# A hybrid encoder step on one core: moving the RWKV front and the dt sums from the mixer's tiles into the projection pass

### Which function is being tuned?

```python
def rwkv7_mix(pb, prev, s0, mu, w0, w_up, a0, a_up, k_k, k_a, r_k, ln_g, ln_b):
    xm = pb + (shifted - pb) * mu
    r, k, v, wl, al = split_last(xm, (D_GROUP, D_GROUP, D_GROUP, RWKV_RANK_W, RWKV_RANK_A))
    decay = jnp.exp(-RWKV_DECAY_SCALE * jax.nn.sigmoid(w0 + jnp.matmul(jnp.tanh(wl), w_up)))
    a = jax.nn.sigmoid(a0 + jnp.matmul(al, a_up))
    kk = hd(k * k_k)
    kk = kk * lax.rsqrt(jnp.sum(kk * kk, axis=-1, keepdims=True) + 1e-12)
    k = k * (1.0 + (a - 1.0) * k_a)
    def step(S, inp):
        r_t, w_t, k_t, v_t, kk_t, a_t = inp
        sa = jnp.einsum('bhvk,bhk->bhv', S, -kk_t)
        S = S * w_t[:, :, None, :] + sa[..., None] * (kk_t * a_t)[:, :, None, :] + v_t[..., None] * k_t[:, :, None, :]
        return S, jnp.einsum('bhvk,bhk->bhv', S, r_t)
    ...
def ssd_scan(x, dt, A, Bm, Cm, h0):
    acs = jnp.cumsum(dt * A, axis=2)
    seg = acs[:, :, :, None, :] - acs[:, :, None, :, :]
    ...
```

### What was edited?

In the projection, items for the RWKV front: each takes one channel tile and one group of 416 tokens, computes the two up matmuls, decays, scan, exponentials and the norm of kk, and stores r̂, κ, k̂, b and rk into new rows of `pc`. The shifted r, k and the low-rank inputs stay in SBUF. Decays at the chunk ends go to a new small tensor `r_ends`. The dt softplus, dt·A and its sums over tokens are made once, at units 3 and 4, and stored as three columns in `dts`. ACT's small loads (33 now) go out three after each root. The small stores (17 now) go out one in every second slot. TensorE's code of the projection is unrolled for 26 units in place of 10.

In the mixer the steps for these go from all engines, and loads bring the finished rows. `load_in` is issued at the end of a tile. HGRN state steps of DVE stand between the steps of the RWKV chunks, the SSD steps between levels of the inverse, and one table holds all of ACT's functions.

```diff
@@ project_pass
+        ago = GROUPS * (u - R_UNIT) + g - 8
+        if ago % 2 == 0 and ago % (4 * GROUPS) < 2 * GROUPS and 0 <= ago < 16 * GROUPS:
+            made += [(name, ago // (4 * GROUPS), ago % (4 * GROUPS) // 2) for name in RWKV_OUTS]
...
+    def rwkv_stages(u, g):
+
+        ago = GROUPS * (u - R_UNIT) + g - 7
+        q, step = ago // (4 * GROUPS), ago % (4 * GROUPS)
+        if 0 <= q < 4 and step < 2 * GROUPS:
+            return [(step % 2, GROUPS * q + step // 2)]
+        return []
...
+                late = GROUPS * (u - last_edge - 1) + g - 2
+                if late % 2 == 0 and 0 <= late < 2 * len(small_stores):
+                    src, dst, made, count, done = small_stores[late // 2]
+                    sync.wait_ge(made, count)
+                    sync.dma_start(dst, src).then_inc(done, 16)
...
-            with act.Fori(0, NT // 2) as i:
-                for j in range(2):
-                    act.wait_ge(normed, 2 * i + 1)
-                    root(2 * i + j, j, 16 * (i + 1), P)
+            for t in range(NT):
+                act.wait_ge(normed, t // 2 * 2 + 1)
+                root(t, t % 2, 16 * (t // 2 + 1), P)
+                if t == 0:
+                    act.wait_ge(lru_w_clear, 1)
+                for dst, src, arrived in loads[3 * t:3 * t + 3]:
+                    act.dma_start(dst, src).then_inc(arrived, 16)
...
+            def rwkv_tanhs(m):
+                at_least(act, rw_out, 5 * m)
+                act.wait_ge(rw_up, m + 1)
+                for k, o in enumerate((rw_w, rw_a)):
+                    act.activation(o[:, :], ps[:, 5 + k, 0:N], ACT.Tanh, scale=0.5, bias=rw_b[:, k, q:q + 1]).then_inc(rw_tanh, 1)
+                act.activation(rw_kk[:, :], rw_k[:, g * N:(g + 1) * N], ACT.Square, scale=rw_vec[:, 0, q:q + 1]).then_inc(rw_square, 1)
+
+            def rwkv_exps(m):
+                act.activation(outs[r][:, :], rw_cum[m % 2][:, :], ACT.Exp).then_inc(rw_exp, 1)
+                act.activation(rw_neg[:, :], rw_cum[m % 2][:, :], ACT.Exp, scale=-1.0).then_inc(rw_exp, 1)
+                act.activation(rw_w[:, :], rw_w[:, :], ACT.Exp).then_inc(rw_exp, 1)
+                load_ln_and_exp(nc, act)
+                act.wait_ge(rw_norm, m + 1)
+                act.activation(rw_kk[:, :], ps[:, 7, 0:N], ACT.Ln, bias=tiny[:, :]).then_inc(rw_root, 1)
+                act.activation(rw_kk[:, :], rw_kk[:, :], ACT.Exp, scale=-0.5).then_inc(rw_root, 1)
...
+            def rwkv_up(m):
+                at_least(pe, rw_tanh, 2 * m)
+                for k, half in enumerate((slice(0, 64), slice(64, 128))):
+                    last = pe.matmul(ps[:, 5 + k, 0:N], up_w[half, q * P:(q + 1) * P], rw_lora[half, g * N:(g + 1) * N], start=True, stop=True)
+                last.then_inc(rw_up, 1)
+            def rwkv_norm(m):
+                pe.wait_ge(rw_square, m + 1)
+                pe.matmul(ps[:, 7, 0:N], headones[:, :], rw_kk[:, :], start=True, stop=True).then_inc(rw_norm, 1)
+            UNROLLED = R_UNIT + 4 * 4
@@ mixer_pass
-        IN_LOADS, LOADS = 2, 7
+        IN_LOADS, LOADS = 5, 7
...
             def load_in(i, j):
-                for dst, t, n in ((xm[j][:, :, :], PB, 13), (xbc[j][:, :, :], XBC, 6)):
+                for dst, t, n in ((kr[j][:, :, 0, :], KAPPA, 4), (rw_in[j][:, :, :], BNEG, 16), (kr[j][:, :, 1, :], RHAT, 4),
+                                  (xbc[j][:, :, :], XBC, 6)):
...
+                chunks = r_ends[:, :, bass.ds(i * NCH + t_first // 64, NCH)].rearrange("q p c -> p q c")
+                sync.dma_start(e_end[j][:, :, :], chunks).then_inc(in_loaded[j], 16)
...
             def tile(i, j, more):
                 at_tile(i)
+                sync.wait_ge(*v_s.at("y_rwkv"))
+                settle()
                 if more:
-                    sync.wait_ge(*v_s.at("bonus_v"))
-                    settle()
-                    sync.wait_ge(*pe_s.at("keys"))
+                    sync.wait_ge(*pe_s.at("y_rwkv"))
                     settle()
                     load_in(i + 2, j)
-                sync.wait_ge(*v_s.at("y_rwkv"))
-                settle()
                 sync.wait_ge(*v_f.before())
...
             'mt_pt', 't_off0', 't0', 'nt_qt', 'b_key0', 'bonus_v', 'qi2_0_0', 'qi2_1_0', 'att_own0', 'att_0',
             'att', 'qi4_0_0', 'qi4_1_0', 'qi8_0_0', 'qi8_1_0', 'qi16_0_0', 'qi16_1_0', 'qi32_0_0', 'qi32_1_0',
-            'h_smid0', 'h_decay0', 'h_state0', 'h_smid1', 'h_decay1', 'h_states', 'rhs0_0', 'sa0_0',
-            'wkv_sum0', 'wkv0', 'rhs1_0', 'sa1_0', 'wkv_sum1', 'wkv1', 'yb_centred', 'yb_normed', 'yd_normed',
+            'rhs0_0', 'h_smid0', 'h_decay0', 'h_state0', 'sa0_0', 'wkv_sum0', 'wkv0', 'h_smid1', 'h_decay1', 'h_states',
+             'rhs1_0', 'sa1_0', 'wkv_sum1', 'wkv1', 'yb_centred', 'yb_normed', 'yd_normed',
             'yb_bonus', 'y_hgrn', 'y_rwkv',
...
-            'kk_norm', 'up', 'acs', 'cb0', 'cb', 'x_tok', 'ssd_inter0', 'ssd', 'yc_ms',
+            'sums', 'head_sums', 'cb0', 'cb', 'x_tok', 'ssd_inter0', 'ssd', 'yc_ms',
...
+            def front_sums(j, prev):
+
                 if prev:
                     pe.wait_ge(*v_s.at("att"))
                     pe.wait_ge(*a_s.at(f"hk_key{rows[-1].start}"))
                 settle()
...
+                for h in range(HEADS):
+                    row = dt_in[j][0:TT, 1, h:h + 1].broadcast_to([TT, P])
+                    last = mm(tile_of(3 + h // 4)[:, h % 4, :], row, c["triu"][0:TT, 0:TT])
+                last.then_inc(*pe_f.did("sums"))
```

More of the change, by code:

```diff
@@ L145, in project_pass @@
     units.append(("shift", PB + 12))
+    R_UNIT = len(units)
     for t in range(4):
@@ L596, in _ @@
                         lru_roots(m)
+                for stage, m in rwkv_stages(u, g):
+                    if stage == 0:
+                        rwkv_tanhs(m)
+                    else:
+                        rwkv_exps(m)
+                if u == R_UNIT:
+                    lora_tanh(g)
+                if (u, g) == (3, 0):
+                    dt_softplus()
                 if units[u - 1][0] == "forget" and g == 2:
@@ new lines, in room_for, with dt_all, link @@
+            def room_for(name, q, g):
+                r, before = out_at[name, q, g]
+                at_least(vec, stored[r], before)
+            def dt_all():
+                n = [0]
+                def link(ins):
+                    n[0] += 1
+                    ins.then_inc(dt_copied_parts, 1)
+                    vec.wait_ge(dt_copied_parts, n[0])
+                dt, d_a = (dt_out[:, :, k, :] for k in range(2))
+                vec.wait_ge(dt_turned, 1)
+                raw = ps[:, 7, 0:TD * HEADS].rearrange("p (t h) -> p t h", h=HEADS)
+                link(vec.tensor_tensor(dt_x[:, 0:NT, :], raw[:, 0:NT, :], bc(dt_par[:, 0, :], 1, NT), ADD))
+                link(vec.tensor_tensor(dt_x[0:TS, NT, :], raw[0:TS, NT, :], dt_par[0:TS, 0, :], ADD))
+                vec.sem_inc(dt_vec, 1)
+                vec.wait_ge(dt_act, 2)
+                link(vec.tensor_scalar(dt_u, dt_e, 1.0, None, ADD))
+                vec.sem_inc(dt_vec, 1)
+                vec.wait_ge(dt_act, 3)
+                log1p(vec, link, dt_e, dt_u, dt_ln, dt, dt_tmp)
+                link(vec.scalar_tensor_tensor(dt, dt_x, 0.0, dt, ALU.max, ADD))
+                link(vec.tensor_tensor(d_a, dt, bc(dt_par[:, 1, :], 1, TD), MUL))
+                vec.sem_inc(dt_vec, 1)
@@ L840, in _ @@
                         lru_output(m)
+                for stage, m in rwkv_stages(u, g):
+                    if stage == 0:
+                        rwkv_decays(m)
+                    else:
+                        rwkv_outputs(m)
+                if (u, g) == (3, 0):
+                    dt_all()
+                if (u, g) == (4, 0):
+                    dt_sums()
                 if units[u - 1][0] == "forget":
@@ L907, in _ @@
                             lru_gates(m)
+                    for stage, m in rwkv_stages(u, g):
+                        if stage == 0:
+                            rwkv_up(m)
+                        else:
+                            rwkv_norm(m)
                 if u == 1:
                     turn_dt()
+                if u == 3:
+                    sum_dt()
             with pe.Fori(UNROLLED // 2, UNITS // 2) as i:
@@ L1126, in fill_masks, with mixer_pass @@
                                 pattern=[[-2, L // 2], [0, 2]], channel_multiplier=1))
-def mixer_pass(nc, tag, T, TT, L, pc, t_first, h_ends, dtr, yt, w, state_in, state_out, ahead=(), ahead_in=None):
+def mixer_pass(nc, tag, T, TT, L, pc, t_first, h_ends, r_ends, dts, yt, w, state_in, state_out, ahead=(), ahead_in=None):
     NCH, NSUB = TT // L, L // SUB
@@ L1476, in _ @@
             act.wait_ge(weights_in, 16 * len(weights))
-            act.activation(neg_a[:, :], dt_par[:, 1, :], ACT.Exp).then_inc(prep_act, 1)
+            load_ln_and_exp(nc, act)
             def f(o, x, fn, name, scale=1.0, **k):
@@ L1544, in front @@
             def front():
[L1545 to L1552 removed]
```

(17 more changed lines are left out.)

550 lines of the change are left out of this document (270 added, 280 removed), and 2 rows, old and new, of the table STEPS.

### What does the profiler show before the change?

The page is one execution under the profiler, slowest core; times in us unless marked ns, Lnnn a source line. Parts: engine busy times, 40 slices in busy tenths (PEclk is TensorE's granted clock), DMA queues, the critical chain, the costliest instruction groups (busy, mean ns, idle before and its releaser), DMA issues. The chain is left out here.

```text
span 3842.1 us, 73942 instructions
## 1 busy us (share of the span) xinstructions
PE 3253.3 (85%) x31034; PEld 2827.8 (74%) x31034; DVE 1653.0 (43%) x2665; ACT 940.2 (24%) x1800; POOL 395.3 (10%) x462
## 2 busy tenths in 40 slices
PE   2799999998899989767877878787856699969998
PEld 1699999997899965456766766676644288858887
DVE  3376322263344423355555556555522233325443
ACT  2166211121122200033333233333321211121111
POOL 3100000000000000222322322222220000000000
PEclk9999999999999989978989899999875899989999
DMA  3111222229322253421311221231133133341111
GB/s 85 29 38 47 73 69 74 66 68 37 69 91 91 91 208 145 138 65 46 89 46 45 75 59 46 54 81 46 32 93 141 40 110 126 120 169 50 66 66 55
DMA packets 362432, 301.38 MB, mean 78 GB/s; under 512 B 83184, under 2 KB 328304, under 8 KB 361168
## 3 DMA queue, kind: packets, MB, share of 16 engines
q1 hardware_dynamic: 334640, 280.60, 25.7%
q0 software_dynamic: 4608, 16.78, 1.1%
q10 hardware_dynamic: 22944, 0.36, 0.4%
HBM read 181.13 MB, written 116.56 MB: 77 GB/s over the span
## 5 line engine op out<-in xcount | busy, mean ns | idle before, releaser
L874 PE MATMUL in_ps<-in_hT_high,in_w_high 128*128 128x420 f32 x2080 | 743.9, 358 | 41.4 <-DVE in_w_low L612 32.7
L874 PE MATMUL in_ps<-in_hT_low,in_w_high 128*128 128x420 f32 x2080 | 735.9, 354 | 0.0
L874 PE MATMUL in_ps<-in_hT_high,in_w_low 128*128 128x420 f32 x2080 | 735.8, 354 | 0.0
L874 PEld LDWEIGHTS in_ps<-in_hT_high,in_w_high 128*128 128x128 f32 x2080 | 392.4, 189 | 51.8 <-issue 45.0
L874 PEld LDWEIGHTS in_ps<-in_hT_low,in_w_high 128*128 128x128 f32 x2080 | 391.9, 188 | 10.0 <-issue 3.2
L874 PEld LDWEIGHTS in_ps<-in_hT_high,in_w_low 128*128 128x128 f32 x2080 | 392.4, 189 | 7.6
L2861 PE MATMUL mixo_ps<-mixo_w_high,mixo_y_high 128*128 128x512 f32 x512 | 158.7, 391 | 17.2 <-DVE mixo_w_low L2837 17.2
L677 DVE SCALAR_TENSOR_TENSOR in_outs<-in_th,in_ps 128x416 f32<-128x416 f32 x100 | 58.7, 588 | 232.3 <-ACT in_th L482 228.2
L2861 PE MATMUL mixo_ps<-mixo_w_low,mixo_y_high 128*128 128x512 f32 x512 | 158.6, 391 | 0.0
L2861 PE MATMUL mixo_ps<-mixo_w_high,mixo_y_low 128*128 128x512 f32 x512 | 158.5, 391 | 0.0
L482 ACT ACTIVATE in_th<-in_ps 128x416 f32<-128x416 f32 x100 | 51.9, 519 | 351.2 <-PE in_ps L874 309.7
(11 more groups left out here) (632 smaller groups left out, 6253.9 us busy)
## 6 DMA issues: line engine op xcount, KB each, us to landing
pc<-in_outs SPq DMA_DIRECT2D x215, 208.0 KB, 1.9
in_w_tile<-in_w_in_dram SPq DMA_DIRECT2D x52, 512.0 KB, 3.8
mixo_y_in<-yt SPq DMA_DIRECT2D x16, 1024.0 KB, 5.8
mixp_xm<-pc SPq DMA_DIRECT2D x16, 832.0 KB, 5.8
mixp_gate_io<-pc SPq DMA_DIRECT2D x48, 256.0 KB, 3.4
mixp_hg_in<-pc SPq DMA_DIRECT2D x16, 768.0 KB, 6.7
yt<-mixp_gate_io SPq DMA_DIRECT2D x16, 768.0 KB, 4.5
pc<-in_full SPq DMA_DIRECT2D x8, 1040.0 KB, 5.1
```

Of the source, the lines that this page charges most:

```text
L874: last = pe.matmul(o, left(a, k), right(b, k), start=p is passes[0], stop=p is passes[-1])
```

### How fast was the old version?

| what | value |
|---|---|
| median of 3 runs | 3847.43 us (3846.17 to 3848.41) |
| profiled execution | 3843.84 us |
| its span in the profile | 3842.1 us, 73942 instructions |
| TensorE matmuls busy | 3253.3 us (85%) |
| DVE, ACT, POOL busy | 1653.0, 940.2, 395.3 us (43%, 24%, 10%) |
| granted TensorE clock, mean | 0.932 |
| DMA | 301.38 MB, mean 78 GB/s |

### What happened to the run time?

Change in run time: -1.7%.

The change makes the kernel 1.7% faster: 3781.27 us in the median of 4 runs (3779.50 to 3785.05) beside 3846.80 of before on the same chip (4 runs), ratio 0.9833, interval 0.9816 to 0.9850. The prediction was 3718: the sign is right and the time lies in the range, but the gain is 65.5 us where 129 were forecast.

What follows compares the result with a forecast made beforehand. TensorE was taken to bound the projection, with waits in the mixer. Terms -17 - 33 + 37 - 90 - 14 - 12 = -129 us from 3843.8, plus 3.6 to the median: 3718 us; 8-in-10 range 3648 to 3800.

Steps and rivals of the forecast that it cites:

- 1 and 2, head and small stores: Head: first ACT root no longer waits for small loads, -17 us; projection: spread small stores end the weight wait, -33 us.
- 3, projection: Projection: 20 RWKV front items add 32 us of matmuls and 5 us of lag, +37 us.
- Rival (b): Projection: the items' chain across engines falls behind, +50 to +60 us, time 3768 to 3778 us; chance 0.15.
- 5, first front and sample mixer: Before the first prompt tile and in the sample tile: decay-step chain and table loads go, -14 and -12 us.
- 4, the tiles: Prompt mixer: 11.1 us saved per tile less a new 5 us wait for dt at `sums`, -90 us over 15.
- Sum 11.1 us: Savings per prompt tile: matmuls 2.7 and 0.2, rhs wait 2.9, yc wait 2.7, table loads 2.6 us.
- The rhs wait: Prompt tiles: TensorE's wait for DVE's rhs copy goes, as the copy moves ahead of HGRN steps, 2.9 us per tile.
- The two table loads: Prompt tiles: two ACT table loads leave the chain from yb's variance to the tile's end, 2.6 us per tile.
- (a): Prompt tiles: loads land before TensorE comes to `sums`; each tile gains 9 to 11 us, time 3643 to 3673; chance 0.2.
- (c): Prompt tiles: the wait at `sums` is 9 to 11 us because r_ends holds SP; 3778 to 3808 us; chance 0.14.
- (d): Prompt tiles: loads come so late that tiles get longer, slower than before; 3850 to 3880 us; chance 0.07.
- (e): Head stays bound by something else and spread stores still delay weights; both gains vanish, 3768 us; chance 0.04.

Runs made afterwards that it cites:

- idle matmuls: Matmuls whose result nobody reads, 16 per prompt tile, put ahead of the wait for dt in the changed kernel: 3761.54 us; with yc steps late too, 3698.23 us.
- dt loaded first: Changed kernel with dt as the first load, on its own semaphore, and `sums` waiting for it alone: 3721.03 us.
- both edits: Changed kernel with dt loaded first and DVE's yc steps moved behind the second chunk's copy of sa: 3678.82 us.
- the loads spread: Kernel with dt loaded first and yc steps late, plus the next tile's kr, rw and e_end loads issued mid-tile: 3678.19 us.

### Why was the prediction right and wrong?

**What bounds the kernel: right.** In the projection TensorE's added work was paid to the last; in the mixer the waits were the matter.

**1 and 2, head and small stores: right.** -18.1 and, with the projection of the run that has these alone, -35.3 us (-17 and -33), and nothing was given back. Each store takes SP 0.43 us among the slots, where a burst had cost 3.1 a store.

**3, projection: right.** +40.2 us against +37. The sum is nearer than its parts: 32 us of matmuls and 5 of lag were forecast, 37.2 and 3.0 were measured. The chain across the engines stayed hidden: in the whole projection TensorE waits 3.0 us for `lru_th` in 8 waits. The Trainium skill's page "ScalarE: Activation LUTs", section "What ACT_TABLE_LOAD costs", would have made it some 50 us longer, by the estimate in the prediction. The runs side with the row of 1.28 us: in an item of the change the next activation starts 0.01 us behind its load (554.51 + 1.28 = 555.79). Rival (b) falls.

```profile
554.51 1.28 ACT L94 ACT_TABLE_LOAD   x1
555.80 0.61 ACT L669 ACTIVATE in_lru_th<-in_ps,in_tiny 128x416 f32<-128x416 f32 x1
```

**5, first front and sample mixer: right.** -14.7 and, with the last tile in it, -14.1 (-14 and -12).

**4, the tiles: wrong, and in the step "Sum 11.1 us", the savings.** The price against it was right: dt was issued at 2249.89, 18 us after the tile's opening at 2231.84, landed some 4 us later (forecast: 23 to 24 us after the opening), TensorE came to the sums some 17 us after it in most tiles (forecast: 17 to 19), and waits 5.24 us a tile (5). Over 15 periods, from the two lists of waits and the two stretches, the 68 us that are missing are:
- *The rhs wait*, "now stands ahead of the HGRN steps": -43 forecast, -12 found. True of the first chunk alone; in the second DVE's yc steps, which the change moved up, took the HGRN steps' place. I priced the wait by the list and looked at one copy of two. Moving the yc steps further back gave 43 us, 24 of them this wait and 18 faster matmuls.
- *The two table loads*, "in the chain from yb's variance to the end of the tile: 2.6": -39 forecast. They went (none stands in the prompt's periods now; before there were 60, four a tile, of which the earlier trace rows lists one line), but the only wait of TensorE that could end with that chain besides yc, rms, was 14.4 us: I priced a chain on ACT that mostly ran beside TensorE. This is read from the lists; no run brings the table loads back. And TensorE now waits 23 us more for yb on its way to the same norms.
- *The inverse*: -33 that I had not counted (qi, tu_inv), from the SSD steps between the levels. With the new small waits for sa, lev and yd, +23, and the waits for instructions, -7, this comes out as -17.
- *The clock*, left out: 11 us of the removed work came back as slower matmuls (busy -32.8, not -43.5), which I put down to the clock (0.92 to 0.89). The idle matmuls price the low clock behind the wait for dt at 20 us here, and at 41 with the rhs wait gone.

31 + 25 + 23 - 17 + 11 = 73, where 68 us are missing; the lists hold the sixteenth tile too, so they do not close to the microsecond. The prediction priced the wait for the load at its length; here it cost its length, plus the time at 1.2 GHz behind it, less the waits for instructions that it hid. By the runs, taking the dt wait away was worth 4 us a period, not 5.24 + 1.3.

**The rivals.** (a) came true for the first tile alone, 63.29 us, whose loads were there; (c)'s time, 3778 to 3808, was hit for another reason: the wait was not 9 to 11 us. (d) and (e) did not happen.

**What stays open.** What sets TensorE's waits for instructions. They grew when it ran faster and fell when idle matmuls slowed it. In every version traced, two of them (1.7 to 3.3 and 0.8 to 2.0 us) stand at each of the six places where TensorE's loop of two tiles jumps back; longer unrolling was not tried. Away from the jumps, the traces of before, of the change, of dt loaded first, of both edits and of the loads spread hold 39 such waits of 1.5 us or more: 33 stand where the DMA share is above 0.5, the other six where it is 0.32 to 0.46 (the periods average 0.21 to 0.28). Whether the loads hold up TensorE's instructions, or only run at the place where it uses them up fastest, no run tells: none takes the loads away.

### What carries over to other kernels?

When a step is moved ahead of others on one engine, look for every place where the same wait occurs, and at what moves into the gap: a wait's total in a list goes only if each of its instances goes. Price a saving on another engine only by the wait that it ends on the bounding engine. And a wait of TensorE in a stretch of many small matmuls costs the lower clock behind it too: a load that is small and needed first should be issued first, and where a wait stays, idle matmuls that fit in it can pay.
